# A decoder layer on eight cores: the second scale's column step moved into the value products, and the first gate's row made in two reduced-precision parts before the scores

**Profile.** How to read it: one execution, slowest core, us unless ns; L and a number is a source line. 1 busy time by engine, 2 the same in 40 slices (tenths; PEclk the granted TensorE clock), 3 DMA queues, 4 the chain that set the end, 5 groups by cost and what they waited for, 6 DMA issues and landing times.

```text
span 371.2 us, 4953 instructions; the slowest of 8 cores (368.4 to 371.2 us)
## 1 busy us (share of the span) xinstructions
PE 353.6 (95%) x1808; PEld 290.4 (78%) x1808; DVE 310.1 (84%) x400; ACT 216.8 (58%) x309; POOL 44.5 (12%) x35
## 2 busy tenths in 40 slices
PE   0999999999999999999999999999999999999993
PEld 0887777888888887899888888877877888888883
DVE  0558675889999999938999799789969998898885
ACT  1657243721013576756532398698389996987942
POOL 0102000077433920000000000020000000000000
PEclk9999999999999999999999999999999999999997
DMA  7999999723579999999599999979999999999921
GB/s 183 312 320 337 325 324 289 265 97 113 161 237 279 321 331 329 343 306 323 180 288 315 349 331 338 308 252 281 332 341 343 329 310 318 342 332 332 296 97 57
DMA packets 29052, 104.52 MB, mean 282 GB/s; under 512 B 3490, under 2 KB 3746, under 8 KB 28900
## 3 DMA queue, kind: packets, MB, share of 16 engines
q1 hardware_dynamic: 28228, 102.60, 85.0%
q0 software_dynamic: 368, 1.31, 1.1%
q10 hardware_dynamic: 432, 0.30, 0.3%
HBM read 103.67 MB, written 0.52 MB: 281 GB/s over the span
## 4 chain that ended last, share of the span: by engine, by line
PE 65%; issue 26%; DVE 3%; DMA 2%; POOL 1%; ACT 1%; POOLq 0%; ACTq 0%; DVEq 0%
PE bank L1262 18%; PE bank L1264 18%; PE bank L1263 18%; PE bank L1502 4%; PE bank L1286 3%; DMA vecs<-vec_in 2%; PE bank L1313 2%; DVE wsplit L809 2%; PE bank L1302 1%; DVE zt L809 1%; PE bank L1296 1%; PE bank L1514 1%; PE bank L1462 0%; POOL o_sq L489 0%; DVE z L1124 0%
## 5 line engine op out<-in xcount | busy, mean ns | idle before, releaser
L538 ACT ACTIVATE wsplit<-stage 128x1024 fp32r<-128x1024 f32 x51 | 53.0, 1061 | 49.5 <-DMA stage<-weights_in 34.3
L809 DVE TENSOR_TENSOR wsplit<-stage,wsplit 128x1024 fp32r<-128x1024 f32 x51 | 63.0, 1267 | 6.4 <-ACT wsplit L538 6.1
L1262 PE MATMUL bank<-xt,wsplit 128*128 128x512 f32 x128 | 51.4, 402 | 0.8 <-DVE xt L880 0.8
L1264 PE MATMUL bank<-xt,wsplit 128*128 128x512 f32 x128 | 49.9, 390 | 0.0
L1263 PE MATMUL bank<-xt,wsplit 128*128 128x512 f32 x128 | 49.9, 390 | 0.0
L809 DVE TENSOR_TENSOR wsplit<-mlp_stage,wsplit 128x1024 fp32r<-128x1024 f32 x31 | 35.8, 1216 | 0.8 <-ACT wsplit L538 0.8
L538 ACT ACTIVATE wsplit<-mlp_stage 128x1024 fp32r<-128x1024 f32 x31 | 31.3, 1058 | 2.2 <-PE bank L1264 1.8
L1262 PEld LDWEIGHTS bank<-xt,wsplit 128*128 128x128 f32 x128 | 24.0, 188 | 7.6 <-issue 1.8
L1264 PEld LDWEIGHTS bank<-xt,wsplit 128*128 128x128 f32 x128 | 24.0, 188 | 5.2
L809 DVE TENSOR_TENSOR wsplit<-rows_stage,wsplit 128x1024 fp32r<-128x1024 f32 x23 | 27.2, 1218 | 0.7
L1263 PEld LDWEIGHTS bank<-xt,wsplit 128*128 128x128 f32 x128 | 24.1, 188 | 4.4
(11 more groups left out here) (211 smaller groups left out, 761.6 us busy)
## 6 DMA issues: line engine op xcount, KB each, us to landing
stage<-weights_in SPq DMA_DIRECT2D x51, 512.0 KB, 14.1
mlp_stage<-weights_in SPq DMA_DIRECT2D x31, 512.0 KB, 17.9
stage<-mod_in SPq DMA_DIRECT2D x23, 512.0 KB, 13.2
rows_stage<-weights_in SPq DMA_DIRECT2D x23, 512.0 KB, 16.6
keys_stage<-mod_in SPq DMA_DIRECT2D x11, 512.0 KB, 14.1
zt_stage<-weights_in SPq DMA_DIRECT2D x11, 512.0 KB, 12.7
stage<-xtok_in SPq DMA_DIRECT2D x7, 512.0 KB, 14.0
x_stage<-weights_in SPq DMA_DIRECT2D x6, 512.0 KB, 11.4
```

The costliest lines, as they stand in the source:

```text
L538: act.activation(split_part(s, 0), staged_unit(p), ACT.Copy).then_inc(hi_made, 1)
L809: return v.tensor_tensor(into, value, high.bitcast(F32), ALU.subtract)
L1262: mm(into, stationary(0), moving(0), start=start, stop=False)
L1264: return mm(into, stationary(1), moving(0), start=False, stop=stop)
```

**Old kernel.**

- time, median of 3: 372.16 us (371.88 to 373.9)
- the profiled execution's own time: 372.95 us
- its span on the slowest core (core 7): 371.2 us (other cores 368.4 to 370.1)
- granted TensorE clock, by core: 0.994 to 0.998
- busy: PE / DVE / ACT / POOL: 95% / 84% / 58% / 12%
- chain that ended last: PE 65%, issue 26%, DVE 3%, DMA 2%, POOL 1%, ACT 1%
- PE's waits from 100 us to the end: 0.5 us in two waits, both for VectorE's low parts (`wsplit` L809)

**Computes.**

```python
cond = jax.nn.silu(c)
mod = cond @ ada_w[l] + ada_b[l]
sh1, sc1, gt1, sh2, sc2, gt2 = [m[:, None, :] for m in jnp.split(mod, 6, axis=-1)]
h = rms_norm(x, norm_mix_g[l]) * (1.0 + sc1) + sh1
y = retention(h, ret_w_in[j], ret_w_out[j])      # q, k, v, g = h @ w_in; scores; (silu(g) * rms_norm(o)) @ w_out
x = x + (1.0 + gt1) * y
h = rms_norm(x, norm_mlp_g[l]) * (1.0 + sc2) + sh2
x = x + (1.0 + gt2) * squared_relu_mlp(h, mlp_w1[l], mlp_w2[l])
return rms_norm(x, final_norm_g)
```

**Change tried.** The row of `gt1` leaves its place between gate units 3 and 4. Its sum is split like a weight unit (ScalarE high, VectorE low, one turn of the `wsplit` ring, after the last gate unit and before token unit 0), and TensorE makes the row by four fp32r products with ones after the last gate unit and before the scores. ScalarE reads the two banks after score sets 0 and 1. The column step of `sc2` leaves `mix_out`: its ones product stands after the first pair's value products, its two transposes two units later, both ahead of `turn_heads((0, 1))`; ScalarE's copy and VectorE's gains move ahead too, and the banks change.

```diff
 SPLIT_UNITS = [unit for unit in STREAM if unit[0] in ("w", "x")]
+GATE1_ROW = ("row", GT1)
+SPLIT_UNITS.insert(SPLIT_UNITS.index(("x", 0)), GATE1_ROW)
...
-        SC2_BANKS, SH2_BANK = (7, 6), 4
+        SC2_BANKS, SH2_BANK = (3, 4), 4
...
# ScalarE
-            weights_hi(W_G, 8)
-            gate_row(0, (2, 3), gate1)
-            weights_hi(W_G + 8, 5)
+            weights_hi(W_G, 13)
...
             weights_hi(W_G + 13, 3)
+            s = SPLIT_INDEX[GATE1_ROW]
+            act.wait_ge(mod_added, summed_through(("bias", GT1)))
+            act.wait_ge(unit_used, s - SPLIT_SLOTS + 1)
+            act.activation(split_part(s, 0), gt1_sum[:, :], ACT.Copy).then_inc(hi_made, 1)
...
             for n in range(8):
                 score_high(n)
+                if n < 2:
+                    act.wait_ge(unit_used, through(GATE1_ROW))
+                    gate_half(n, 2 + n, gate1).then_inc(gate1_read, 1)
...
             o_square(0)
             o_square(1)
+            act.wait_ge(scale2_acc, 1)
+            act.activation(scale2_rows[:, :], bank[SC2_BANKS[0]][:, 0:2 * P], ACT.Copy).then_inc(scale2_read, 1)
             weights_hi(W_OUT + 1, 1)
...
             zt_high(3)
-            act.wait_ge(scale2_acc, 1)
-            act.activation(scale2_rows[:, :], bank[SC2_BANKS[0]][:, 0:2 * P], ACT.Copy).then_inc(scale2_read, 1)
...
# VectorE
+            s = SPLIT_INDEX[GATE1_ROW]
+            dve.wait_ge(hi_made, s + 1)
+            low(split_part(s, 1), gt1_sum[:, :], split_part(s, 0)).then_inc(split, 1)
             token_unit(0)
...
             make_z(0)
             make_z(1)
+
+            dve.wait_ge(mod_cols_done, 1)
+            (the two gains operations, moved here from behind W_OUT + 6)
             zt_low(0)
...
# TensorE
                 for kt in range(KT):
                     token_rows(("w", W_G + pair * KT + kt), GATE_BANKS[2 * pair:2 * pair + 2], own_h(kt), kt == 0, kt == KT - 1)
-                    if pair == 0 and kt == 3:
-
-                        pe.wait_ge(k_read, 8)
-                        pe.wait_ge(mod_added, summed_through(("bias", GT1)))
-                        mod_row(gt1_sum, (2, 3))
                 if pair == 0:
 
-                    pe.wait_ge(row_read, 1)
+                    pe.wait_ge(k_read, 8)
                     pe.wait_ge(q_roped, 2)
...
             pe.wait_ge(qt_read, 2)
+            pe.wait_ge(ones_r_done, 1)
+            wait_split(GATE1_ROW)
+            for x in range(2):
+                for i in range(2):
+                    last = mm(bank[2 + i][:, :], ones_r[:, :], unit_cols(GATE1_ROW, half(i))(x), start=x == 0, stop=x == 1)
+            last.then_inc(unit_used, 1)
+
             pe.wait_ge(roped, 2 * HEADS)
             for n, (h, b) in enumerate(SCORE_SETS):
...
+                if n in (4, 5):
+                    pe.wait_ge(gate1_read, n - 3)
...
             head_outputs(0, range(4, KT))
-            head_outputs(1, range(4, 7))
-            turn_heads((0, 1))
-            head_outputs(1, (7,))
-            mix_out(range(4))
-            turn_heads((2, 3))
-
             pe.wait_ge(mod_added, summed_through(("mod", SC2, KT - 1)))
             (the ones product of sc2_sum, four groups)
             last.then_inc(scale2_acc, 1)
-            mix_out(range(4, 6))
+            head_outputs(1, range(4, 6))
             pe.wait_ge(scale2_read, 1)
             (the two transposes of scale2_rows)
             last.then_inc(mod_cols_done, 1)
-            mix_out(range(6, VT - 4))
+            head_outputs(1, (6,))
+            turn_heads((0, 1))
+            head_outputs(1, (7,))
+            mix_out(range(4))
+            pe.wait_ge(mods2_done, 1)
+            turn_heads((2, 3))
+            mix_out(range(4, VT - 4))
```

More of the change, by code:

```diff
@@ L326, in build @@
         sc_done, sc_masked, sc_hi, sc_read = sem("sc_done"), sem("sc_masked"), sem("sc_hi"), sem("sc_read")
-        gated = sem("gated")
+        gated, gate1_read = sem("gated"), sem("gate1_read")
         low_paired, low_summed, low_joined = sem("low_paired"), sem("low_summed"), sem("low_joined")
@@ L641, in _, with gate_half @@
             weights_hi(W_Q + 2, KT - 2)
[L643 to L648, removed]
-            weights_hi(W_G, 8)
-            gate_row(0, (2, 3), gate1)
-            weights_hi(W_G + 8, 5)
+            def gate_half(i, b, into):
+                return act.activation(into[:, half(i)], bank[b][:, :], ACT.Identity, bias=ones[:, 0:1])
+            weights_hi(W_G, 13)
             for n in range(2):
@@ L787, in _ @@
                     if (i, kt) == (0, 5):
-                        gate_row(1, (5, 2), gate2)
+                        act.wait_ge(row_done, 1)
+                        for n, b in enumerate((5, 2)):
+                            last = gate_half(n, b, gate2)
+                        last.then_inc(row_read, 1)
                     if kt == 4 and i and MLP_ORDER[i - 1][0] == 1:
@@ L1136, in _ @@
             make_z(1)
+            dve.wait_ge(mod_cols_done, 1)
+            turned = bank[SC2_BANKS[1]][:, 0:2 * P].rearrange("p (c g q) -> p g c q", g=GROUPS, q=QUAD)[:, :, :, 0]
+            v.tensor_tensor(gains[:, 1, :].rearrange("p (g c) -> p g c", g=GROUPS), turned,
+                            bias1[:, 1, :].rearrange("p (g c) -> p g c", g=GROUPS), ALU.add).then_inc(mods2_done, 1)
+            dve.wait_ge(mods2_done, 1)
+            v.tensor_tensor(gains[:, 1, :], gains[:, 1, :], gain32[:, 1, :], ALU.mult).then_inc(mods2_done, 1)
             zt_low(0)
@@ L1147, in _ @@
             zt_low(3)
[L1148 to L1156, removed]
+            weights_lo(W_OUT + 6, VT - 6)
             weights_lo(W_MLP, 2)
-            dve.wait_ge(row_read, 1)
+            dve.wait_ge(gate1_read, 2)
             dve.wait_ge(late_in, 16)
@@ L1215, in _ @@
                         hidden_low(TURNS[i])
-            dve.wait_ge(row_read, 2)
+            dve.wait_ge(row_read, 1)
             dve.wait_ge(unit_used, through(mlp_unit(len(MLP_ORDER) - 1, KT - 5)))
@@ L1504, in _ @@
                 last.then_inc(sc_done, 1)
-            pe.wait_ge(ones_r_done, 1)
             def row_sums(part):
@@ L1615, in turn_hidden @@
                     else:
-                        pe.wait_ge(row_read, 2)
+                        pe.wait_ge(row_read, 1)
                     for i in range(4):
```

**Estimate beforehand.** TensorE was taken as back to back from 100 us to the end, its work and waits paid in full. Gate row +0.7 us and scale step +1.0 us made +1.7 us, to 373.9 us, range 372.6 to 375.0 us.

**After the run.** Slower: a run takes 0.52% more time than it did.

| | before | changed |
|---|---|---|
| time, median of 9 each | 372.52 us (371.88 to 373.9) | 374.19 us (373.68 to 374.93) |
| ratio | | 1.0052, 95% interval 1.0043 to 1.006 |
| span of the profiled execution's slowest core | 371.2 us | 372.3 us (other cores 369.8 to 371.9) |
| granted TensorE clock, by core | 0.994 to 0.998 | 0.994 to 0.997 |
| TensorE's waits for VectorE's low parts, 95 us to the end | 0.5 us in 2 | 2.6 us in 4, the longest 1.4 us |

A forecast was written before the change was run, and what follows sets the result against it.

The forecast's parts named there:

- The sum of 1.7 us, to 373.9 us: Whole kernel: +0.7 us in the gates and +1.0 us in the output product make +1.7 us, to 373.9 us.
- the two terms: Net +0.7 us for the gate row's move, net +1.0 us for the scale step's move ahead of the head transposes.
- The chance: Whole kernel: slower by over 0.5% (above 374.0 us) 0.44, within 0.5% 0.50, faster by over 0.5% 0.06.
- The step that the row was hidden behind VectorE: Gate unit 7: without the row TensorE waits some 1.5 us, gains 0.2 us, then pays 0.93 us; net +0.7 us.
- the prediction's opening premise: TensorE from 100 us to the end: back to back, its work and every wait opening on it paid in full.
- The step that the wait comes from VectorE's list: Gate unit 7: VectorE, full and independent of the row, delivers the low part at about 146.7 us; wait some 1.5 us.
- The step that the scale step was hidden inside the head chain: Output product: the step ran inside the chain's time for nothing; ahead of the transposes it delays the chain, net +1.0 us.
- The step that the row is cheaper in parts: Gate row: 1.72 us as an f32 product, 0.93 us as four fp32r products with ones, so 0.79 us goes.
- The strongest way to the other side, 371.1 us: VectorE runs earlier, the head chain shortens; only 0.79 us and the old 0.25 us wait go, to 371.1 us.
- What of the added work was free: Before the scores: ScalarE's extra high part and VectorE's extra low part fall into idle time.

The follow-up runs named there:

- The gate part alone: The kernel before with all edits to the row of `gt1` and none to the scale step: ratio to before 1.0025, +0.9 us.
- the scale part alone: The kernel before with all edits to the scale step of `sc2` and none to the gate row: ratio to before 1.0026, +1.0 us.

**Why the prediction was right, and where a term of it was too small.**

The main cause: both pieces of TensorE's work stood at places where VectorE, not TensorE, set the pace, so taking them away there gave nothing, and both were put at places where TensorE is the bound, so they were paid there in full. The gate part alone made the kernel 0.9 us slower (ratio 1.0025) and the scale part alone 1.0 us (ratio 1.0026); together they give the measured 1.0052, from 372.52 to 374.19 us.

**The sum of 1.7 us, to 373.9 us: right.** The measured time lies 0.3 us above it. That comes from the starting point, not from the sum: the forecast started from 372.16 us, the first three executions, and the median of nine is 372.52 us. In the trace the two terms come to 0.94 + 0.95 = 1.89 us, 0.2 us more than forecast. The chance was put just under even on a loss of more than 0.5%, and the loss was 0.52%, so the forecast could not tell the two sides of that line.

**The step that the row was hidden behind VectorE: right in kind, too small in size.** The prediction said that without the row TensorE would wait some 1.5 us for the low part of gate unit 7, that 0.2 us of slack would be gained, and that the new row's 0.93 us would make +0.7 us. The wait opened (1.38 us in the listing), but there was no slack: from behind gate unit 3 to the scores TensorE takes 19.06 us before, 19.06 us with the row simply left out (time ratio 1.0001), and 20.00 us in the changed kernel. So the prediction's opening premise, that TensorE is back to back from 100 us on and all its work is paid in full, fails at this place, as its own next step said. The term is +0.94 us, the new row's 0.93 us whole. The 0.2 us came from comparing the start of unit 7 (about 146.9 us in the prediction, 146.84 us in the timeline) with the end of its low part (145.49 + 1.22 = 146.71 us) and taking the difference for slack. The second matmul is the better witness. TensorE's timeline of the kernel before, core 7, the first two products of unit 7:

```profile
146.84 0.42 PE L1262 MATMUL bank<-wsplit,h_own 128*128 128x512 f32 x1
147.10 0.40 PE L1263 MATMUL bank<-wsplit,h_own 128*128 128x512 f32 x1
```

The second started at 147.10 us, 0.39 us after that end; in the changed kernel it started at 146.43 us, again 0.39 us after the end at 146.04 us. On all 8 cores of both kernels it is 0.38 to 0.40 us. TensorE was already paced by VectorE there, in a stall too short for a bracket: the step to that second matmul was 0.26 us where 0.23 us is usual, and it was 0.23 us with the low part made earlier.

**The step that the wait comes from VectorE's list: right.** With the low part of unit 7 put ahead of the second rotation of the queries, and no work added or removed, the wait of 1.38 us went, the stretch from behind gate unit 3 to the scores fell from 20.00 to 18.94 us, and the changed kernel's ratio to before fell from 1.0052 to 1.0016. The rest of the loss is the scale step's. The high part had been there long before: at this place of the kernel before, ScalarE made it at 138.53 us and VectorE's low part followed at 145.49 us. The Trainium skill, page "PSUM — Partial Sum Buffer", section "Engine vs sequencer instructions", says that VectorE's queue is strictly first in, first out; the trace agrees, with the low part behind the rotation at 144.82 us in the changed kernel and moving only when its place in the list moved.

**The step that the scale step was hidden inside the head chain: right.** The prediction said that the chain from the transposes of heads 0 and 1 to unit 6 of the output weights sets that stretch, and that 1.0 us of TensorE's work ahead of it moves it back whole. The chain took 12.85 us in the kernel before and in the changed one, and 12.84 to 12.85 us in all six variants, with one part of the change alone, with work left out or with VectorE's order changed. With the scale step left out of the kernel before the time ratio was 1.0003; left out of the changed kernel, the ratio to before fell from 1.0052 to 1.0018. The stretch ahead of the chain grew from 4.09 to 5.04 us. The two waits that took the work's place were forecast at about 1.3 us in sum and are listed as 0.51 and 0.47 us. The bracket undercounts: it runs from the end of the instruction before, while the next would have started before that end. By start times in the changed kernel, from the second head transposes to unit 4 it is 251.34 - 249.79 = 1.55 us, where the first transposes are followed after 0.79 us, and from the last product before unit 6 to unit 6 it is 254.80 - 253.95 = 0.85 us in place of 0.23 us: 0.76 + 0.62 = 1.4 us, near the forecast.

**The step that the row is cheaper in parts: right, and worth nothing here.** Four fp32r products took 0.93 us in place of 1.72 us for two f32 ones. The Trainium skill, page "FP8 and Floating Point Precision", section "TensorE Precision Notes", says that true FP32 goes through the array in 4 passes; the trace agrees roughly, 0.86 us for a 128x512 product in f32 against 0.23 us from one fp32r product to the next, 3.7 times.

**The strongest way to the other side, 371.1 us: did not happen.** It needed VectorE to come earlier once ScalarE was no longer held by the row, and the head chain to shorten. ScalarE did go on, with its next high part at 140.15 us in place of 144.08 us, but VectorE was full (9.96 us busy in each 10 us from 130 to 150 us) and did not follow, and the head chain stayed at 12.85 us.

**What of the added work was free: as said.** ScalarE's copy of the sum and VectorE's subtraction for the new row, 1.08 and 1.21 us, opened no wait: TensorE went from the last gate product at 159.16 us to the row at 159.39 us and on to the scores at 160.32 us, step on step.

**What to carry to other kernels.**

An engine that shows 10.00 us of work in every 10 us, as TensorE did from 100 to 250 us in the kernel before, may still be paced by another at single places. Before TensorE's work is moved or made cheaper, look at when the input of the next few steps arrives: where it arrives just as it is used, the work in front of it is free as it stands, and a later place where nothing is late is the dearest one for it. Leaving the work out altogether is the cheapest test of what moving it can give, and a stall too short for a bracket can show in the step to the second matmul.

**What the runs showed of the hardware that was not expected.**

GpSimd's inverse root of 128x2 values took 0.71 us for the first pair of heads and 1.61 us for the second, in the kernel before and in the changed one (spans on GpSimd are rough, but the two sizes came back within 0.01 us on all cores of all eight kernels). VectorE stood idle during the first; during the first 1.05 us of the second it ran a low part of 1.22 us with both operands in SBUF. GpSimd's timeline of the changed kernel, core 5:

```profile
238.59 0.71 POOL L491 TENSOR_TENSOR o_sq<-o_sq,power 128x2 f32<-128x2 f32 x1 [17.04 <-DVE o_sq L1129]
247.01 1.61 POOL L491 TENSOR_TENSOR o_sq<-o_sq,power 128x2 f32<-128x2 f32 x1 [7.71 <-DVE o_sq L1129]
```

The Trainium skill, page "SBUF — State Buffer", section "Who interferes with whom", says that a VectorE instruction with two inputs in SBUF contends with a GpSimd instruction that reads SBUF. The two lines fit that, but no run took the low part away, so the cause of the 0.9 us is not shown. The operation lies on the head chain, from the transposes of heads 0 and 1 to unit 6 of the output weights, that took 12.85 us here.
